# Folding the output halves of light experts on TensorE, and moving small ScalarE and VectorE operations by one weight unit, in an fp32 two-layer encoder with 2-of-8 experts

## The chip, the cores and the metric

One core of a Trainium2 chip runs the whole program; the other cores do nothing. The metric is the device time of one execution in microseconds, as the median over runs. TensorE is PE in the profile, VectorE DVE, ScalarE ACT, GpSimd POOL, SyncE SP.

## What is computed

Two encoder layers over 256 tokens of width 1024, all in fp32. Layer 0 has dilated attention, cross-attention into 256 memory rows and a dense SwiGLU; layer 1 has Fourier mixing, the same cross-attention, and then the part that this change touches: a top-2-of-8 mixture of SwiGLU experts, each 1024 to 3584 to 1024.

```python
def _moe_swiglu(h, router_w, router_b, w_gate, w_up, w_down):
    t = h.reshape(B * S, D)
    logits = (t @ router_w) + router_b
    top_logits, top_idx = lax.top_k(logits, TOP_K)
    gates = jax.nn.softmax(top_logits, axis=-1)
    combine = einsum('tk,tke->te', gates, one_hot(top_idx, N_EXPERTS))
    y = zeros_like(t)
    for e in range(N_EXPERTS):
        y = y + combine[:, e:e + 1] * _swiglu(t, w_gate[e], w_up[e], w_down[e])
    return y
```

followed by a LayerNorm of 2^0.5 * x + y.

## The kernel before

**Units.** The weights of all layers are laid out as units of 128x2048 fp32, 1 MiB each. Products of fp32 precision are made from fp32r parts: ACT copies a unit to its high part, HI (hi_expert, L817, the copy at L826), DVE subtracts to get the low part, LOD or LOE (lo_expert, L1403, at L1406), and PE multiplies three times per chunk (high by high, high by low, low by high; `three`, L1575 to L1579). An expert has 7 steps of 512 hidden columns; a step has two gate units, two up units and two down units, so 42 units per expert, 336 in all. SP loads them (load, L466, issue at L477) into 8 raw buffers, 6 called RAW and 2 called EXTRA; each load waits until the unit that was in its buffer before has its low part. HI and the low parts have 6 slots each: HI of unit k waits until PE has used unit k-6 (the semaphore `used`).

**Heavy and light experts.** The experts are sorted by their number of tokens at run time and then taken in turn: places 0, 2, 4, 6 are heavy (up to 128 tokens), places 1, 3, 5, 7 light (SMALL, L282; up to 64 tokens, HC). A heavy unit costs 12 matmuls of 128x512. For a light one the 64 tokens' high parts fill columns 0 to 63 of the stationary tile XES (later EHTS) and the same tokens' low parts columns 64 to 127, so 8 matmuls do (light_in, L1993; light_down, L2002). Output rows s and s + 64 then have to be summed: for gate and up by a matmul with FOLD, a 128x128 matrix of ones where the row and column numbers agree modulo 64 (fold_gate, L2021; fold_up, L2025).

**Rounds.** The loop `for r in range(LAG, HEAVY_STEPS)`, r = 2 to 27, stands once on each engine (ACT L950, DVE L1511, PE L2045, SP L499), with the order of the work written out by hand. Round r has 12 units from b = base(r): heavy gate b, b+1, heavy up b+2, b+3, light down b+4, b+5, light gate b+6, b+7, light up b+8, b+9, heavy down b+10, b+11. PE's order: heavy_in b, b+1; transposes of the light hidden block EH (hidden_t, L1903, at L1906); heavy_in b+2, b+3; light_down b+4, b+5; light_in b+6; transposes of the heavy hidden block; light_in b+7 to b+9; fold_gate; heavy_down b+10, b+11; fold_up. Between them ACT and DVE do small operations on 128x512 blocks: light_gate (GS copy, L919), light_up (US copy, L925), light_silu (L930), light_mult on DVE (EH, L1491), light_hidden_hi on ACT (EHTS, L934) and light_hidden_lo on DVE (L1495) after the transposes; and for the heavy expert heavy_silu (L905), heavy_mult (L1479), heavy_hidden_hi (L909) and heavy_hidden_lo (L1483). Each engine takes its list in order. On ACT the round is:

```python
hi_units(b, 2)            # then, where r % STEPS == 0, y_out of a heavy expert
hi_units(b + 2, 2)
light_hidden_hi(ls - 1)
hi_units(b + 4, 1)
heavy_silu(r, b + 2)
hi_units(b + 5, 1)
```

and at its end hi_units(b + 11, 1), light_up(ls), light_silu(ls). DVE has the same shape: two LO, light_mult, two LO, light_hidden_lo, two LO (b+4, b+5), heavy_mult, then LO of b+6 and so on.

**Rows in and out.** POOL fetches an expert's token rows from xg_rows by an indirect DMA into XGS (gather, L578, issue at L582), 128 rows for every expert; PE transposes them (gathered_half, L1865), ACT and DVE split them. When an expert is done, y_out (L843) on ACT scales its output by the gates into Y (L849), and POOL adds Y's rows to acc_rows by an indirect DMA with add (scatter_add, L585). A light expert has two output rows per token, s and s + 64. Its Y is therefore added twice, first with the indices IDXA (L593: rows 0 to 63 to their tokens, the others to spare rows behind the sum), then, when that has landed, with IDXB (L597: rows 64 to 127). Experts 0 to 6 are added in this way; the eighth goes into the last sum by a matmul. DVE makes the indices in slot_rows (L1389).

Of the kernel before, what the change touches and what calls it, by code (L numbers as in the profile page):

```python
# [5 lines left out]
def hybrid_encoder(nc, t):  # L6
# [12 lines left out]
    P = 128  # L19
# [10 lines left out]
    PW = 512  # L30
# [30 lines left out]
    CAP = P  # L61

    ctx = ExitStack()
    with ctx:
# [95 lines left out]
        IDXA = at("IDXA", [P, NE], i32, M1 + 10240)  # L160
        IDXB = at("IDXB", [P, NE], i32, M1 + 10272)
        PERM = at("PERM", [P, NE], i32, M1 + 10304)
        ROWV = at("ROWV", [P, 1], f32, M1 + 10336)
# [77 lines left out]
        y_done, sadd_done, xacc_in = sem("y_done"), sem("sadd_done"), sem("xacc_in")  # L241
        fy_done, fscat_done = sem("fy_done"), sem("fscat_done")
# [95 lines left out]
        def smalls(n):  # L338
            return sum(1 for e in SMALL if e < n)

        def ids_count(n):

            return 2 * n + 2 * smalls(n) if isinstance(n, int) and n <= NE else n * 2 + 2 * len(SMALL)

        def sadd_count(n):

            return n + smalls(n) if isinstance(n, int) and n <= NE else n + len(SMALL)
# [195 lines left out]
        def _(gp):  # L543
# [34 lines left out]
            def gather(k):  # L578
# [3 lines left out]
                gp.indirect_dma_start(XGS[:, :], None, XGD[:, :], bass.IndirectOffsetOnAxis(ap=IDX[:, k:k + 1], axis=0),  # L582
                                      bounds_check=S - 1, oob_is_err=False).then_inc(xgs_in, 16)

            def scatter_add(j):  # L585

                gp.wait_ge(y_done, 2 * (j + 1))
                if j == 0:
                    gp.wait_ge(accd_done, 16 * (TT + 1))
                else:  # L590
                    gp.wait_ge(sadd_done, 16 * sadd_count(j))
                if j in SMALL:
                    gp.indirect_dma_start(ACCD[:, :], bass.IndirectOffsetOnAxis(ap=IDXA[:, j:j + 1], axis=0), Y[:, :],  # L593
                                          None, compute_op=ALU.add).then_inc(sadd_done, 16)
                    gp.wait_ge(sadd_done, 16 * (sadd_count(j) + 1))
                rows = IDXB if j in SMALL else IDX
                gp.indirect_dma_start(ACCD[:, :], bass.IndirectOffsetOnAxis(ap=rows[:, j:j + 1], axis=0), Y[:, :], None,  # L597
# [9 lines left out]
            gp.wait_ge(sadd_done, 16 * sadd_count(NE - 1))  # L607
# [3 lines left out]
            with gp.If(n_pass > 1):  # L611
# [4 lines left out]
                gp.wait_ge(sadd_done, 16 * sadd_count(2 * NE - 1))  # L616
# [5 lines left out]
        def _(act):  # L622
# [220 lines left out]
            def y_out(j, bank=5):  # L843

                act.wait_ge(ids_done, ids_count(j + 1))
                if not (isinstance(j, int) and j == 0):
                    act.wait_ge(sadd_done, sadd_count(j) * 16)
                for half in range(2):
                    nc.scalar.activation(Y[:, half * PW:(half + 1) * PW], PS[:, bank + half], ACT.Copy,  # L849
                                         scale=CG[:, bass.ds(j, 1)]).then_inc(y_done, 1)  # L850

# [94 lines left out]
            hi_units(7, 2)  # L946
            heavy_hidden_hi(0)
            heavy_silu(1, 6)
# [1309 lines left out]
```

## Time and profile before

| what | value |
|---|---|
| median of 3 runs | 1449.54 us (1446.48 to 1450.71) |
| the profiled execution | 1448.81 us |
| its span, first to last instruction | 1447.0 us |
| granted TensorE clock, mean | 0.987 |
| PE busy | 1374.1 us, 95% of the span |
| DVE busy | 1126.6 us, 78% |
| ACT busy | 932.9 us, 64% |
| POOL busy | 62.5 us, 4% |
| HI copies of expert units, L826 | 330 at 1.91 us |
| low parts of expert units, L1406 | 330 at 2.28 us |
| loads of expert units | 336 of 1 MiB, 8.1 to 8.2 us to landing (median) |
| HBM traffic | 442.79 MB read, 8.91 MB written |

A busy share is the time in which an engine had at least one instruction running. PE's matmuls overlap one another (a 128x512 one shows 0.39 us but the next starts 0.23 us later), so PE's share says little about its peak. The expert stage takes from about 525 us to 1430 us.

### The profile page before, as it was taken

What the parts mean: (1) busy time and instruction counts of PE and PEld (TensorE: products, weight loads), DVE (VectorE), ACT (ScalarE), POOL (GpSimd) and SP (SyncE); (2) the same over time, 40 slices, a digit from 0 to 9 for tenths busy, and PEclk for the clock granted to TensorE, in tenths of its full rate; (3) what the DMA queues carried; (4) which work ended last, traced back from release to release, by engine and by line L of the source; (5) the groups of instructions that cost most, each with busy time, mean ns of one, the idle gap of its engine ahead of it and who ended that gap; (6) DMA issues with size and microseconds to landing.
All of it is one profiled execution on the core that took longest, in us unless ns stands there. A gap on an engine that the chain in (4) does not pass through costs nothing.

```text
span 1447.0 us, 15831 instructions
## 1 busy us (share of the span) xinstructions
PE 1374.1 (95%) x6104; PEld 1084.7 (75%) x6104; DVE 1126.6 (78%) x880; ACT 932.9 (64%) x769; POOL 62.5 (4%) x45
## 2 busy tenths in 40 slices
PE   8999988999999889999999999999999999999986
PEld 6888767888877678777777777777777777777764
DVE  6445567555467678998999999898999999989976
ACT  5443444444334457777877878778877778778873
POOL 0000001000000001000010100010100001100000
PEclk9999999999999989999999999999999999999998
DMA  9755415555544568999999999999999999999992
GB/s 372 261 195 176 146 42 203 202 175 188 184 155 167 194 257 327 394 402 401 370 417 390 385 421 409 385 408 405 356 422 421 400 397 402 375 408 421 408 366 85
DMA packets 65967, 451.90 MB, mean 312 GB/s; under 512 B 7655, under 2 KB 7799, under 8 KB 13537
## 3 DMA queue, kind: packets, MB, share of 16 engines
q1 hardware_dynamic: 60912, 434.20, 76.5%
q0 software_dynamic: 4976, 16.65, 4.0%
q8 instruction: 50, 0.82, 0.2%
q14 instruction: 29, 0.23, 0.0%
HBM read 442.79 MB, written 8.91 MB: 312 GB/s over the span
## 4 chain that ended last, share of the span: by engine, by line
PE 61%; DVE 28%; ACT 5%; issue 4%; DMA 1%; SPq 0%; ACTq 0%; DVEq 0%
PE PS L1577 16%; PE PS L1579 16%; PE PS L1578 16%; DVE LOE L1406 12%; DVE LOD L1406 8%; ACT HI L826 4%; PE PS L1997 2%; PE PS L1998 2%; PE PS L2027 2%; PE PS L2023 1%; PE PS L1585 1%; DVE EH L1479 1%; PE PS L1906 1%; DVE LOD L1042 1%; DMA RAW<-in_w 1%
## 5 line engine op out<-in xcount | busy, mean ns | idle before, releaser
L826 ACT ACTIVATE HI<-RAW 128x2048 fp32r<-128x2048 f32 x248 | 465.4, 1912 | 2.7 <-PE PS L1579 2.7
L1406 DVE TENSOR_TENSOR LOE<-RAW,HI 128x2048 fp32r<-128x2048 f32 x124 | 281.1, 2285 | 41.5 <-ACT HI L826 41.4
L1406 DVE TENSOR_TENSOR LOD<-RAW,HI 128x2048 fp32r<-128x2048 f32 x124 | 281.1, 2285 | 12.9 <-ACT HI L826 12.9
L1042 DVE TENSOR_TENSOR LOD<-RAW,HI 128x2048 fp32r<-128x2048 f32 x71 | 162.6, 2291 | 162.5 <-ACT HI L628 162.5
L628 ACT ACTIVATE HI<-RAW 128x2048 fp32r<-128x2048 f32 x71 | 135.9, 1914 | 196.1 <-PE PS L1579 190.8
L1997 PE MATMUL PS<-HI,XES 128*128 128x512 f32 x448 | 187.3, 418 | 29.2 <-DVE LOD L1406 17.5
L1577 PE MATMUL PS<-HI,XEH 128*128 128x512 f32 x448 | 187.6, 419 | 0.0
L1579 PE MATMUL PS<-HI,XEL 128*128 128x512 f32 x448 | 175.2, 391 | 0.0
L826 ACT ACTIVATE HI<-EXTRA 128x2048 fp32r<-128x2048 f32 x82 | 156.8, 1913 | 0.0
L1577 PE MATMUL PS<-HI,XTH 128*128 128x512 f32 (+1 forms) x384 | 149.1, 388 | 3.9 <-DVE XTL L1053 3.9
L1579 PE MATMUL PS<-HI,XTL 128*128 128x512 f32 (+1 forms) x384 | 147.4, 384 | 0.0
L1578 PE MATMUL PS<-LOD,XTH 128*128 128x512 f32 (+1 forms) x384 | 147.2, 383 | 0.0
L1997 PEld LDWEIGHTS PS<-HI,XES 128*128 128x128 f32 x448 | 84.6, 189 | 76.4 <-DVE LOE L1406 31.9
L1577 PEld LDWEIGHTS PS<-HI,XEH 128*128 128x128 f32 x448 | 84.2, 188 | 21.8 <-issue 6.0
L1579 PEld LDWEIGHTS PS<-HI,XEL 128*128 128x128 f32 x448 | 84.0, 188 | 18.4
L1406 DVE TENSOR_TENSOR LOE<-EXTRA,HI 128x2048 fp32r<-128x2048 f32 x41 | 93.6, 2282 | 3.1 <-ACT HI L826 3.1
L1406 DVE TENSOR_TENSOR LOD<-EXTRA,HI 128x2048 fp32r<-128x2048 f32 x41 | 93.7, 2286 | 2.5 <-ACT HI L826 2.5
L2016 PE MATMUL PS<-HI,EHTS 128*128 128x512 f32 x224 | 89.8, 401 | 1.9 <-DVE EHTS L1495 1.9
L1577 PE MATMUL PS<-HI,EHTH 128*128 128x512 f32 x224 | 89.5, 400 | 1.5 <-DVE LOE L1406 1.5
L1578 PE MATMUL PS<-LOE,XEH 128*128 128x512 f32 x228 | 88.9, 390 | 0.0
L1998 PE MATMUL PS<-LOE,XES 128*128 128x512 f32 x224 | 88.8, 397 | 0.0
L1998 PE MATMUL PS<-LOD,XES 128*128 128x512 f32 x224 | 88.0, 393 | 0.0
(252 smaller groups left out, 2198.6 us busy)
## 6 DMA issues: line engine op xcount, KB each, us to landing
RAW<-in_we SPq DMA_DIRECT2D x254, 1024.0 KB, 8.1
EXTRA<-in_we SPq DMA_DIRECT2D x82, 1024.0 KB, 8.2
RAW<-in_w SPq DMA_DIRECT2D x71, 1024.0 KB, 4.9
RAW<-in_w SPq DMA_DIRECT2D x3, 512.0 KB, 7.8
acc_rows<-X POOLq DMA_DIRECT2D x3, 512.0 KB, 4.4
MTF<-in_memt SPq DMA_DIRECT2D x4, 256.0 KB, 6.3
XTF<-in_xt SPq DMA_DIRECT2D x1, 1024.0 KB, 13.4
X<-in_x SPq DMA_DIRECT2D x1, 1024.0 KB, 19.2
```

Source lines behind the costliest of these rows:

```text
L628: nc.scalar.activation(HI[:, u % RD], RAW[:, u % R], ACT.Copy).then_inc(hi_done, 1)
L826: nc.scalar.activation(HI[:, split_slot(o)], raw_buf(n), ACT.Copy).then_inc(hi_done, 1)
L1042: nc.vector.tensor_tensor(LOD[:, u % RD], RAW[:, u % R], HI[:, u % RD].bitcast(f32), ALU.subtract).then_inc(lo_done, 1)
L1406: nc.vector.tensor_tensor(lo_slot(split_slot(o)), raw_buf(n), HI[:, split_slot(o)].bitcast(f32), ALU.subtract).then_inc(lo_done, 1)
L1479: nc.vector.tensor_tensor(EH[:, :], PS[:, 1], ESIG[:, :], ALU.mult).then_inc(eh_done, 1)
L1577: nc.tensor.matmul(out, xh, wh, start=first, stop=False)
L1578: nc.tensor.matmul(out, xh, wl, start=False, stop=False)
L1579: return nc.tensor.matmul(out, xl, wh, start=False, stop=last)
L1997: nc.tensor.matmul(PS[:, bank], XES[:, k0 + i, :], wh[:, i, :], start=(k0 + i == 0), stop=False)
L1998: last = nc.tensor.matmul(PS[:, bank], XES[:, k0 + i, :], wl[:, i, :], start=False, stop=(k0 + i == KC - 1))
L2016: nc.tensor.matmul(PS[:, 5 + half], EHTS[:, 2 * h + i, :], wh[:, i, cols], start=begin, stop=False)
L2027: nc.tensor.matmul(PS[:, 1], FOLD[:, :], US[:, :], start=True, stop=True).then_inc(foldu_done, 1)
```

## The change

1. **Fold of Y.** For light experts Y (still 128 rows) is multiplied with FOLD on PE (fold_y, two matmuls into PSUM banks 5 and 6, in the round of y_out, after fold_gate) and copied back to Y by ACT (y_folded, in the next round, ahead of HI of b+2). POOL then adds 64 rows once. The first light_down of the next light expert waits for the copies (`yf_done`), as it writes the same banks.
2. **64 rows.** A light gather fetches 64 rows for 128. XES's low half is made from the columns of these 64 rows. The index arrays IDXA, IDXB and ROWV go, and with them three DVE operations per light expert.
3. **One unit later.** On ACT light_hidden_hi goes behind HI of b+4, and light_up and light_silu go behind HI of the next round's b. On DVE light_hidden_lo goes behind LO of b+4. In the rounds ahead of the loop and in its first one heavy_hidden_hi(0), heavy_silu(1), heavy_mult(0) and heavy_hidden_lo(0) move by one to three units in the same way.

The order of loads and of PE's units stays as it was. The diff, without the removed tensors and the branch for a second pass:

```diff
@@ -335 +333 @@
 
         HC = CAP // 2
 
-        def smalls(n):
-            return sum(1 for e in SMALL if e < n)
-
         def ids_count(n):
 
-            return 2 * n + 2 * smalls(n) if isinstance(n, int) and n <= NE else n * 2 + 2 * len(SMALL)
-
-        def sadd_count(n):
-
-            return n + smalls(n) if isinstance(n, int) and n <= NE else n + len(SMALL)
+            return n * 2
+
+        def folds(n):
+
+            return 2 * sum(1 for e in SMALL if e < n)
 
         GATHERS = 2 * NE
 
@@ -579 +574 @@
 
                 gp.wait_ge(ids_done, ids_count(k + 1))
                 gp.wait_ge(gat_done, 2 * k)
-                gp.indirect_dma_start(XGS[:, :], None, XGD[:, :], bass.IndirectOffsetOnAxis(ap=IDX[:, k:k + 1], axis=0),
+                n = HC if k in SMALL else CAP
+                gp.indirect_dma_start(XGS[0:n, :], None, XGD[:, :], bass.IndirectOffsetOnAxis(ap=IDX[0:n, k:k + 1], axis=0),
                                       bounds_check=S - 1, oob_is_err=False).then_inc(xgs_in, 16)
 
             def scatter_add(j):
@@ -588 +584 @@
                 if j == 0:
                     gp.wait_ge(accd_done, 16 * (TT + 1))
                 else:
-                    gp.wait_ge(sadd_done, 16 * sadd_count(j))
+                    gp.wait_ge(sadd_done, 16 * j)
                 if j in SMALL:
-                    gp.indirect_dma_start(ACCD[:, :], bass.IndirectOffsetOnAxis(ap=IDXA[:, j:j + 1], axis=0), Y[:, :],
-                                          None, compute_op=ALU.add).then_inc(sadd_done, 16)
-                    gp.wait_ge(sadd_done, 16 * (sadd_count(j) + 1))
-                rows = IDXB if j in SMALL else IDX
-                gp.indirect_dma_start(ACCD[:, :], bass.IndirectOffsetOnAxis(ap=rows[:, j:j + 1], axis=0), Y[:, :], None,
+                    gp.wait_ge(yf_done, folds(j + 1))
+                n = HC if j in SMALL else CAP
+                gp.indirect_dma_start(ACCD[:, :], bass.IndirectOffsetOnAxis(ap=IDX[0:n, j:j + 1], axis=0), Y[0:n, :], None,
                                       compute_op=ALU.add).then_inc(sadd_done, 16)
 
             gp.wait_ge(xgd_done, 16 * TT)
@@ -844 +838 @@
 
                 act.wait_ge(ids_done, ids_count(j + 1))
                 if not (isinstance(j, int) and j == 0):
-                    act.wait_ge(sadd_done, sadd_count(j) * 16)
+                    act.wait_ge(sadd_done, j * 16)
                 for half in range(2):
                     nc.scalar.activation(Y[:, half * PW:(half + 1) * PW], PS[:, bank + half], ACT.Copy,
                                          scale=CG[:, bass.ds(j, 1)]).then_inc(y_done, 1)
+
+            def y_folded(n):
+
+                for half in range(2):
+                    act.wait_ge(foldy_done, folds(n) + half + 1)
+                    nc.scalar.activation(Y[:, half * PW:(half + 1) * PW], PS[:, 5 + half], ACT.Copy).then_inc(yf_done, 1)
 
             def again(e):
                 ub = e * EXP_U + (PASS_U + U_MOE)
@@ -943 +943 @@
             gathered_hi(0, 5)
             hi_units(6, 1)
             heavy_silu(0, 2)
-            hi_units(7, 2)
-            heavy_hidden_hi(0)
-            heavy_silu(1, 6)
-            hi_units(9, 1)
+            hi_units(7, 3)
             for r in range(LAG, HEAVY_STEPS):
                 b, ls = base(r), r - LAG
-                hi_units(b, 2)
+                hi_units(b, 1)
+                if r == LAG:
+                    heavy_hidden_hi(0)
+                    heavy_silu(1, 6)
+                else:
+                    light_up(ls - 1, b - 2)
+                    light_silu(ls - 1)
+                hi_units(b + 1, 1)
                 if r % STEPS == 0:
                     act.wait_ge(used, U_MOE + b)
                     y_out(heavy_of(r)[0] - 2, 2)
-                hi_units(b + 2, 2)
+                if r > LAG and light_of(ls - 1)[1] == 0 and ls > STEPS:
+                    y_folded(light_of(ls - 1)[0] - 2)
+                hi_units(b + 2, 3)
                 if r == LAG:
                     heavy_hidden_hi(1)
                     gathered_hi_small(1, 0)
                 else:
                     light_hidden_hi(ls - 1)
-                hi_units(b + 4, 1)
                 heavy_silu(r, b + 2)
                 hi_units(b + 5, 1)
                 if light_gather(r) is not None:
@@ -978 +983 @@
                     gathered_hi_half(2 * heavy_gather(r), 1, 7)
                 light_gate(ls, b + 8)
                 hi_units(b + 11, 1)
-                light_up(ls, b + 10)
-                light_silu(ls)
                 if r >= STEPS and light_gather(r + 1) is not None:
                     gathered_hi_small(light_gather(r + 1), 0)
                 if r == HEAVY_STEPS - 4:
                     slots_t()
             ls = LIGHT_STEPS - LAG
-            hi_units(END, 2)
+            hi_units(END, 1)
+            light_up(ls - 1, END - 2)
+            light_silu(ls - 1)
+            hi_units(END + 1, 1)
             act.wait_ge(used, U_MOE + END)
             y_out(NE - 2, 2)
             light_hidden_hi(ls - 1)
@@ -1390 +1397 @@
 
                 dve.wait_ge(sm_done, n + 1)
                 nc.vector.tensor_copy(CG[:, bass.ds(n, 1)], PS[:, 7, 0:1]).then_inc(ids_done, 1)
-                if isinstance(n, int) and n in SMALL:
-                    link(nc.vector.tensor_tensor(ROWV[:, :], PS[:, 7, 1:2], ROWS, ALU.add))
-                    nc.vector.tensor_copy(IDX[:, n:n + 1], ROWV[:, :]).then_inc(ids_done, 1)
-                    nc.vector.tensor_scalar(IDXA[:, n:n + 1], ROWV[:, :], TOP, TOPC, ALU.mult, ALU.add
-                                            ).then_inc(ids_done, 1)
-                    nc.vector.tensor_scalar(IDXB[:, n:n + 1], ROWV[:, :], LOW, LOWC, ALU.mult, ALU.add
-                                            ).then_inc(ids_done, 1)
-                else:
-                    nc.vector.tensor_tensor(IDX[:, bass.ds(n, 1)], PS[:, 7, 1:2], ROWB, ALU.add).then_inc(ids_done, 1)
+                nc.vector.tensor_tensor(IDX[:, bass.ds(n, 1)], PS[:, 7, 1:2], ROWB, ALU.add).then_inc(ids_done, 1)
 
             def lo_expert(ub, o):
                 n = RING[ub - U_MOE + o] if isinstance(ub, int) else slot_of(o)[0]
@@ -1410 +1409 @@
                 chunks = slice(4 * k, 4 * k + 4)
                 dve.wait_ge(xeh_done, 2 * n + k + 1)
                 nc.vector.tensor_tensor(XES[:, chunks, HC:CAP],
-                                        PS[:, 7].rearrange("p (c s) -> p c s", s=CAP)[:, :, HC:CAP],
+                                        PS[:, 7].rearrange("p (c s) -> p c s", s=CAP)[:, :, 0:HC],
                                         XES[:, chunks, 0:HC].bitcast(f32), ALU.subtract).then_inc(xel_done, 1)
 
             def gathered_lo_half(gb, k, bank):
@@ -1502 +1501 @@
             slot_rows(0)
             permute()
             slot_map(1, 1)
-            lo_units(6, 1)
+            lo_units(6, 3)
             heavy_mult(0, 4)
-            lo_units(7, 2)
-            heavy_hidden_lo(0)
             lo_units(9, 1)
             slot_rows(1)
             for r in range(LAG, HEAVY_STEPS):
                 b, ls = base(r), r - LAG
-                lo_units(b, 2)
                 if r == LAG:
+                    lo_units(b, 1)
+                    heavy_hidden_lo(0)
+                    lo_units(b + 1, 2)
                     heavy_mult(1, 8)
+                    lo_units(b + 3, 1)
                 else:
+                    lo_units(b, 2)
                     light_mult(ls - 1)
-                lo_units(b + 2, 2)
+                    lo_units(b + 2, 2)
+                lo_units(b + 4, 1)
                 if r == LAG:
                     heavy_hidden_lo(1)
                     gathered_lo_small(1, 0)
                 else:
                     light_hidden_lo(ls - 1)
-                lo_units(b + 4, 2)
+                lo_units(b + 5, 1)
                 heavy_mult(r, b + 4)
                 if light_gather(r) is not None:
                     gathered_lo_small(light_gather(r), 1)
@@ -2004 +2006 @@
                 n, p = light_of(step)
                 pe.wait_ge(etl_done, l_event(step) + 1)
                 if p == 0 and n > 1:
-                    pe.wait_ge(y_done, 2 * (n - 1))
+                    pe.wait_ge(yf_done, folds(n))
                 for h in range(2):
                     if h == 1 and up_between is not None:
                         fold_up(up_between)
@@ -2017 +2019 @@
                             last = nc.tensor.matmul(PS[:, 5 + half], EHTS[:, 2 * h + i, :], wl[:, i, cols], start=False,
                                                     stop=end)
                     last.then_inc(used, 1)
+
+            def fold_y(n):
+                pe.wait_ge(y_done, 2 * n + 2)
+                for half in range(2):
+                    nc.tensor.matmul(PS[:, 5 + half], FOLD[:, :], Y[:, half * PW:(half + 1) * PW], start=True, stop=True
+                                     ).then_inc(foldy_done, 1)
 
             def fold_gate(step):
                 pe.wait_ge(gs_copied, step + 1)
@@ -2078 +2086 @@
                 light_in(0, 1)
                 light_in(4, 1)
                 fold_gate(ls)
+                if ls > 0 and light_of(ls)[1] == 0:
+                    fold_y(light_of(ls)[0] - 2)
                 if r >= STEPS and light_gather(r + 1) is not None:
                     gathered_half(light_gather(r + 1), 0, 7)
                 if mapped(r) is not None:
```

## Rows read from the trace of the kernel before

**Rows 1.** Two cycles: us, busy PE, PEld, DVE, ACT, POOL; PEclk, DMA share, GB/s

```profile
623.45:849.87 226.42, 218.97 (x950) 169.06 (x949) 206.58 (x132) 177.57 (x135) 14.49 (x5) 1.00 1.00 395
1076.22:1301.79 225.57, 218.68 (x948) 168.75 (x947) 205.88 (x127) 177.90 (x136) 11.21 (x4) 1.00 1.01 401
```

**Rows 2.** The chain of waits, one round: start us, us, what ran

```profile
653.17 1.91 ACT HI L826
...
664.69 4.41 DVE LOE L1406 x2
684.83 1.92 ACT HI L826
```

**Rows 3.** Who waited for whom, 560 to 1370 us: total us, times, longest

```profile
ACT EHTS L934 <- PE PS L1906: 108.3, 25, 4.9
...
DVE LOE L1406 <- ACT HI L826: 39.3, 29, 1.6
ACT US L925 <- PE PS L1998: 34.9, 22, 2.5
```

**Rows 4.** ACT in order of time: start us, us; in brackets the wait ahead

```profile
646.42 1.91 ACT L826 ACTIVATE HI<-RAW 128x2048 fp32r<-128x2048 f32 x1
652.89 0.38 ACT L934 ACTIVATE EHTS<-PS 128x256 fp32r<-128x256 f32 x1 [4.56 <-PE PS L1906]
653.17 1.91 ACT L826 ACTIVATE HI<-RAW 128x2048 fp32r<-128x2048 f32 x1
```

**Rows 5.** DVE in order of time, the same round

```profile
653.30 0.42 DVE L1495 TENSOR_TENSOR EHTS<-PS,EHTS 128x256 fp32r<-128x256 f32 x1 [0.85 <-ACT EHTS L934]
655.11 2.29 DVE L1406 TENSOR_TENSOR LOE<-RAW,HI 128x2048 fp32r<-128x2048 f32 x1 [1.38 <-ACT HI L826]
...
659.61 0.68 DVE L1479 TENSOR_TENSOR EH<-PS,ESIG 128x512 f32<-128x512 f32 x1
```

**Rows 6.** PE in order of time, the same round

```profile
645.91 1.02 PE L2027 MATMUL PS<-US,FOLD 128*128 128x512 f32 x2
...
647.46 0.40 PE L1577 MATMUL PS<-HI,XEH 128*128 128x512 f32 x1
...
652.25 0.60 PE L1906 MATMUL PS<-IDN,EH 128*128 128x128 f32 x4
652.61 0.48 PE L1577 MATMUL PS<-HI,XEH 128*128 128x512 f32 x1
...
658.18 0.39 PE L2016 MATMUL PS<-HI,EHTS 128*128 128x512 f32 x1
658.41 0.39 PE L2017 MATMUL PS<-LOE,EHTS 128*128 128x512 f32 x1
...
662.64 0.47 PE L1997 MATMUL PS<-HI,XES 128*128 128x512 f32 x1 [0.67 <-DVE LOD L1406]
```

**Rows 7.** Group by line and form, 560 to 1400 us: busy us, mean ns

```profile
L849 ACT ACTIVATE Y<-PS,CG 128x512 f32<-128x512 f32 x14 | 8.8, 684 | 7.4 <-PE PS L1579 7.4
```

**Rows 8.** Stretches as in rows 1: quiet, light scatter, heavy scatter, light gather

```profile
1290.00:1360.00 70.00, 68.46 (x294) 52.64 (x293) 64.66 (x36) 54.76 (x39) 0.00 (x0) 1.00 1.01 419
795.00:825.00 30.00, 29.22 (x126) 22.40 (x125) 27.22 (x17) 25.12 (x20) 5.59 (x2) 1.00 1.02 375
712.00:732.00 20.00, 18.88 (x86) 14.96 (x84) 17.27 (x15) 17.47 (x12) 1.61 (x1) 1.00 1.02 395
741.00:761.00 20.00, 19.33 (x86) 15.35 (x85) 17.47 (x11) 15.08 (x11) 4.52 (x1) 1.00 1.01 407
```

**Rows 9.** POOL in order of time, one light scatter and the next gather

```profile
795.71 3.12 POOL L593 DMA_INDIRECT acc_rows<-Y,IDXA  x1 [49.97 <-ACT Y L849]
808.53 2.47 POOL L597 DMA_INDIRECT acc_rows<-Y,IDXB  x1 [9.71 <-DMA acc_rows<-Y,IDXA]
837.83 2.78 POOL L582 DMA_INDIRECT XGS<-xg_rows,IDX  x1 [26.82 <-DVE IDX L1401]
```

**Rows 10.** The raw weight tile RAW, 600 to 1400 us: its loads' landing

```profile
DMA to landing us min/median/max: 5.2/8.2/13.8
```

More of the change, by code:

```diff
@@ L159, in hybrid_encoder @@
         PSEL = at("PSEL", [P, NE, NE], f32, M1 + 3776)
-        IDXA = at("IDXA", [P, NE], i32, M1 + 10240)
-        IDXB = at("IDXB", [P, NE], i32, M1 + 10272)
         PERM = at("PERM", [P, NE], i32, M1 + 10304)
-        ROWV = at("ROWV", [P, 1], f32, M1 + 10336)
         XES = at("XES", [P, KC, CAP], f32r, M1 + 4096)
@@ L241, in hybrid_encoder @@
         y_done, sadd_done, xacc_in = sem("y_done"), sem("sadd_done"), sem("xacc_in")
+        foldy_done, yf_done = sem("foldy_done"), sem("yf_done")
         fy_done, fscat_done = sem("fy_done"), sem("fscat_done")
@@ L606, in _ @@
                     gather(j + 3)
-            gp.wait_ge(sadd_done, 16 * sadd_count(NE - 1))
+            gp.wait_ge(sadd_done, 16 * (NE - 1))
             gp.wait_ge(gat_done, 2 * NE)
@@ L615, in _ @@
                     gather(j + 2)
-                gp.wait_ge(sadd_done, 16 * sadd_count(2 * NE - 1))
+                gp.wait_ge(sadd_done, 16 * (2 * NE - 1))
                 gp.wait_ge(gat_done, 2 * (GATHERS + 1))
@@ L1007, in _ @@
             with act.If(n_pass > 1):
-                gathered_hi(GATHERS, 2)
                 act.wait_ge(used, U_MOE + PASS_U)
                 y_out(NE - 1)
+                y_folded(NE - 1)
+                gathered_hi(GATHERS, 2)
                 with act.Fori(0, NE) as e:
@@ L2114, in _ @@
                 pe.wait_ge(ctt_done, NE)
+                fold_y(NE - 1)
+                pe.wait_ge(yf_done, folds(NE))
                 slot_rows(NE)
```

## The prediction

> **What bounds the kernel now.** I read the utilisation by stretch first. In one cycle of seven rounds of the expert stage (226.42 us) PE is busy 218.97 us, DVE 206.58, ACT 177.57, PEclk is 1.00 and the DMA engines are busy all the time at 395 GB/s [rows 1]. All four are near full, so shares don't decide it. The chain of waits does [rows 2]: it repeats every 31.66 us (653.17 to 684.83). A HI copy on ACT (L826) releases a low-part subtraction on DVE (L1406), DVE then runs one after another until 669.1, and then PE runs until the next such HI copy. That HI copy is unit b+4 of the round. Why does it stand there? The list of waits says that ACT waits 108.3 us in 25 rounds for PE's transposes L1906 before it can write EHTS (light_hidden_hi, L934), and DVE 39.3 us for ACT's HI copies [rows 3]. ACT's order of time shows the cause [rows 4]: HI of b+3 at 646.42, then nothing, EHTS at 652.89 after 4.56 us of waiting, and only then HI of b+4, though its HI slot has been free since unit b-2 was used. DVE sits idle 0.85 us ahead of EHTS and 1.38 us ahead of LO of b+4 [rows 5]. So 2.2 us of DVE per round are lost to an order, and PE pays for it: it waits 0.67 us at b+6 [rows 6] and less at b+8 and b+9.
>
> **Prices, from rows.** PE [rows 6]: time zero is where fold_up's slot ends. fold_up starts at 645.91, and the second group of three heavy matmuls behind it at 647.46. Matmuls follow one another 0.23 us apart (658.18, 658.41), a group takes 0.69, so the fold has cost (647.46 - 0.69) - 645.91 = 0.86 us, and zero is 646.77. Transposes start at 652.25 (t = 5.48); a heavy unit of 12 matmuls is so 5.48 / 2 = 2.74, four transposes take 0.36 to the next start and 0.1 for its slow restart, 0.45. The light down units start at 658.18 (t = 11.41); a light unit of 8, at 0.227 each (2.74 / 12 = 0.228), is 1.81. PE's own work in a round: 6 x 2.74 + 6 x 1.81 + 2 x 0.86 + 2 x 0.45 = 29.9 us. DVE [rows 5]: a subtraction takes 2.2 us behind another one (4.41 for two [rows 2]) and 2.29 alone; a product EH or EHTL of 0.68 makes 0.61 in a row of them (an estimate, by the 0.08 that starts overlap).
>
> **Moved: HI and LO of b+4 ahead of EHTS.** On ACT, HI of b+2, b+3, b+4 follow one another; b+4 takes 1.8 of the 4.56 us that ACT stands idle [rows 4]. EHTS keeps its time (t = 6.12), as it waits for PE. heavy_silu and HI of b+5 come 1.8 us earlier: HI of b+5 runs 6.9 to 8.8. On DVE light_mult ends at t = 1.2; LO of b+2, b+3, b+4 run to about 7.8; EHTS's low half is done at 8.2 (before: 6.9), and PE wants it at 11.41, so that costs nothing. LO of b+5: about 8.8 to 11.0. Now heavy_mult (L1479). Before it stood at 659.61, t = 12.84, with no wait [rows 5]. It needs unit b+3 used, and PE ends that at 11.41 plus 0.17 for the drain of the last matmul, t = 11.58. So the next thing that is late is PE itself, 1.26 us earlier than DVE was. DVE idles there some 0.6 us; the wait moves there and shrinks.
>
> From there the old chain runs on: LO of b+6 12.19 to 14.5. PE ends b+5 at 11.41 + 3.62 = 15.03, so b+6 starts without its wait. b+7, with the transposes, ends at 19.1; b+8 has its LO at 18.9; b+9's LO ends 21.1, seen by PE 0.15 later, so PE waits 0.3 there and ends at 21.2 + 1.81 = 23.0, fold_gate 23.9. EHTL, then LO of b+10 ends at 23.9; PE starts it at 24.05, + 2 x 2.74 + 0.86 = 30.39. Period 30.35 to 30.4 for 31.66: **1.3 us less per round**. DVE reaches the next light_mult at 30.4 too (LO b+11, b', b'+1: 6.6 us behind 23.8), so it is even with PE. There are 25 periods from the round of r = 2 to the end of r = 27: 25 x 1.31 = 32.8 us. Bounds of this term: nothing, if PE wasn't let go, and 25 x (31.66 - 29.9) = 44 us, if every wait of PE went.
>
> **Moved: light_up and light_silu one HI later.** ACT waits 34.9 us for US in 22 rounds [rows 3]; HI of b' now fills that wait. US gets some 0.6 us later than it was, and fold_up wants it two heavy units, 5.5 us, later: nothing. DVE's wait for that HI, a part of the waits for HI goes; it is in the sum above. HI of b' in turn waits for unit b+6, used at t = 17: never late. In the first rounds (r = 2) heavy_hidden_hi(0) falls behind HI of units 9 and 10, and heavy_mult(0) behind two subtractions. PE needs them after 5.5 us of other units, so I cost it at nothing, cover PE's heavy units; without that cover it is 2 x 2.2 us once.
>
> **Added: the fold of Y.** Two FOLD matmuls of 128x512, three times (experts 1, 3, 5). The same shape is fold_up, L2027 [rows 6]; 0.86 each by the pitch above, so 3 x 1.72 = 5.2 us on PE, straight in its path. They wait for Y, written by ACT before heavy_hidden_hi, long done. y_folded on ACT is two copies, as L849 [rows 7], 1.3 us for a pair; it stands ahead of HI of b+2 in the next round, and takes it from the idle time ahead of EHTS (4.56 - 1.8 - 1.3 leaves 1.4). light_down of the next light expert waits for it at t = 11.4: done by about t = 0. If that cover is gone, 3 x 1.3 us.
>
> **Less for POOL and the DMA queues.** A light expert now adds 64 rows once, where it added 128 rows twice, one behind the other; a light gather fetches 64 of 128. The scatter used to be issued at 795.71 [rows 9]; now it waits for y_folded, some 12 us later. The first of the two used to land some 10 to 13 us on (808.53, the second's start, after a wait of 9.71). Behind it on POOL stands only the gather that was issued at 837.83 after waiting 26.82 us for its own ids. Room enough; the next Y of a heavy expert is four rounds off. DVE loses three tiny operations per light map, 0.5 us each, off the path: nothing. SP's queue is not edited, but it follows DVE's LO, so it now has to bring a round's 12 x 1.049 MB in 30.4 us, 414 GB/s. Can it? In a stretch with no indirect transfer the stream makes 419 GB/s; around a light scatter 375 over 30 us, around a heavy one 395 over 20 us [rows 8]. A cycle of before moves 395 x 226.42 = 89.4 MB [rows 1]; less 0.79 MB of scatter and 0.26 of gather it is 88.4 MB, at 419 GB/s 211 us. The light scatter costs (419 - 375) / 419 x 30 = 3.2 us of stream, a quarter of the rows 0.8; the heavy one (419 - 395) / 419 x 20 = 1.1. A light gather (407 over 20 us) costs 0.6, half of it 0.3. Together 213 us. My cycle needs 226.4 - 7 x 1.31 + 1.72 = 219. So the queue keeps up on average with 6 us to spare in 219; it is the next thing to bind. HI copies wait for no transfer now, at a median of 8.2 and a longest of 13.8 us to land [rows 10]. For single late ones I take off 0.5 us per cycle, so 1.5 us, between 0 and the 12 us that rival (a) would add.
>
> The Trainium skill (DMA: Bandwidth & Descriptors, section Where 436 GB/s comes from) speaks against the change: for transfers between HBM and SBUF the HBM side, some 358 GB/s per core, is said to bind. By that a cycle's 88.4 MB would take 247 us, and no reordering of ACT and DVE could gain anything. The trace disagrees: the kernel before moves 419 GB/s for 70 us [rows 8].
>
> **Sum.** -32.8 + 5.2 + 1.5 = -26.1 us against the profiled execution: its own time is 1448.8 us, 1447.0 of it span. 1422.7. The median of the runs is 0.7 above it: **1423.4 us**.
>
> **Rivals.**
> (a) The DMA queue binds. For: DMA busy share 1.00, and 414 GB/s wanted of 419. Against: 6 us spare per cycle by the sum above. If the light scatter still costs its 3.2 us and the stream is never better than 401 GB/s, the best full cycle of before [rows 1], a cycle takes 88.4 / 401 = 220.4, plus 2 for waits of ACT that now hold EHTS and US behind a late HI: 222.4. Gain 4 x 25 / 7 = 14: 1435. It would show as ACT waiting for a DMA at L826. By the rule of the Trainium skill cited above the queue would bind earlier still; its figure is excluded by the 419 GB/s of the trace.
> (b) The wait only changes its place, and it ends slower. Place: heavy_mult, behind PE's unit b+3. If b+3 was used at t = 12.84 or later, DVE would wait there as long as it now waits ahead of EHTS, nothing would be gained, and the Y folds would be left: + 5.2, 1454.7. PE's row at 658.18 puts that end at 11.6, so 1.26 us would have to come from somewhere. From 12.84 - 5.2 / 25 = 12.6 on it is slower than before.
> (c) The moved operations are off the path and the Y fold falls into PE's waits at b+10: 1449.5. Against it stands the chain [rows 2].
> (d) PE alone binds at 29.9 a round: 44 - 5.2 = 38.8 less, 1411. It needs LO of b+9 0.3 us and of b+10 0.15 us earlier than I make them.
>
> **How the numbers follow.** Forecast as worked out 0.62, (a) 0.20, (d) 0.08, (c) 0.05, (b) 0.05. The forecast's own range is 1416 to 1431 (the 1.31 could be 1.0 to 1.6). The range 1411 to 1438 takes in (a) and (d) and leaves (b) and (c) out, with the tails. About 0.3%, 4.3 us, is what a measurement of this kernel can tell from no change. Faster by more 0.90, within it 0.05, slower by more 0.05.
>
> **What would show it.** Right: the chain repeats every 30.4 us; no idle of DVE ahead of LO of b+4; a new wait of some 0.6 us of DVE for PE at the heavy product in each round; PE's wait at b+6 gone; a cycle of 219 us; landings of 9 to 11 us in the median. EHTS still waits for PE, but for about 2.8 us. Wrong: a period of 31.7 with DVE's wait for PE at the heavy product near 2 us, that is (b); ACT or DVE waiting for RAW or EXTRA to land, that is (a); a wait of PE for Y or for the folded Y, which I cost at nothing.

## The result, and the profile after

| | before | after |
|---|---|---|
| median | 1449.49 us, 4 runs (1446.48 to 1450.71) | **1424.15 us**, 4 runs (1423.02 to 1425.36) |
| the profiled execution, its span | 1448.81, 1447.0 us | 1423.24, 1421.4 us |
| granted clock, mean | 0.987 | 0.990 |
| PE, DVE, ACT busy | 1374.1, 1126.6, 932.9 us | 1364.3, 1123.2, 932.0 us |
| HBM read, written | 442.79, 8.91 MB | 441.74, 6.55 MB |

The ratio of the times (after by before, as in all that follows) is 0.983, with a 95% interval of 0.9817 to 0.9843: 25.3 us faster, where 26.1 were forecast.

The page of the profile gives the shares of the engines in the chain. Before it gave PE 61%, DVE 28%, ACT 5%, issue 4%; after it gives:

```profile
PE 77%; DVE 18%; ACT 3%; issue 1%; DMA 1%; SPq 0%; ACTq 0%; DVEq 0%
```

Rows of the chain after (start us, us, what ran; L2035 is fold_up, L2026 the new fold_y):

```profile
610.46 0.86 PE PS L2035 x2
...
640.88 0.86 PE PS L2035 x2
...
671.31 0.86 PE PS L2035 x2
...
792.43 1.72 PE PS L2026 x4
799.61 0.86 PE PS L2035 x2
...
891.79 0.86 PE PS L2035 x2
```

From one fold_up to the next it is now 30.42 and 30.43 us, where the chain of before repeats every 31.66 [rows 2]; seven rounds take 220.48 us (671.31 to 891.79) for 226.42 [rows 1]. The fold of Y stands whole in the chain, 1.72 us. The next rows show the engines in one ordinary round (start us, us; in brackets the wait ahead). DVE:

```profile
641.78 0.69 DVE L1490 TENSOR_TENSOR EH<-PS,ESIG 128x512 f32<-128x512 f32 x1
...
648.99 0.42 DVE L1494 TENSOR_TENSOR EHTS<-PS,EHTS 128x256 fp32r<-128x256 f32 x1
650.41 2.29 DVE L1405 TENSOR_TENSOR LOD<-EXTRA,HI 128x2048 fp32r<-128x2048 f32 x1 [1.00 <-ACT HI L820]
653.17 0.69 DVE L1478 TENSOR_TENSOR EH<-PS,ESIG 128x512 f32<-128x512 f32 x1 [0.47 <-PE PS L1581]
```

ACT:

```profile
647.70 0.38 ACT L934 ACTIVATE EHTS<-PS 128x256 fp32r<-128x256 f32 x1 [4.39 <-PE PS L1908]
647.98 0.60 ACT L905 ACTIVATE ESIG<-PS 128x512 f32<-128x512 f32 x1
648.46 1.92 ACT L820 ACTIVATE HI<-EXTRA 128x2048 fp32r<-128x2048 f32 x1
```

PE:

```profile
640.72 1.02 PE L2035 MATMUL PS<-US,FOLD 128*128 128x512 f32 x2
...
642.27 0.40 PE L1579 MATMUL PS<-HI,XEH 128*128 128x512 f32 x1
...
656.60 0.39 PE L1999 MATMUL PS<-HI,XES 128*128 128x512 f32 x1
```

Time zero of the round, found as in the prediction, is 642.27 - 0.69 = 641.58. The heavy product starts at 653.17, t = 11.59 (11.58 was forecast), and PE starts b+6 at t = 15.02 (15.03 was forecast) without the wait of 0.67 us [rows 6]. DVE has lost the 0.85 and 1.38 us that it waited ahead of EHTS and of LO of b+4 [rows 5]; in their place it waits 1.00 for HI of b+5, which now is the copy behind EHTS, and 0.47 for PE at the heavy product. The list of waits, 560 to 1345 us (total us, times, longest), says it for all rounds, and holds no wait of ACT or DVE for a transfer:

```profile
ACT EHTS L934 <- PE PS L1908: 87.9, 22, 4.9
DVE LOD L1405 <- ACT HI L820: 27.4, 30, 1.4
...
ACT XES L824 <- PE PS L1873: 17.1, 6, 3.3
...
DVE EH L1478 <- PE PS L1581: 10.4, 22, 0.5
```

The loads of RAW, 600 to 1400 us:

```profile
DMA to landing us min/median/max: 5.6/7.9/11.2
```

POOL adds a light expert's rows once, 12.7 us after Y's first copies ended (783.97 and 1.25), since it waits for y_folded (L850); before, two stood 12.8 us apart [rows 9]:

```profile
797.97 2.16 POOL L591 DMA_INDIRECT acc_rows<-Y,IDX  x1 [61.74 <-ACT Y L850]
```

**Where the 25.6 us of span came from.** fold_up's first matmuls mark the rounds. A period is the time from one fold_up to the next, and the loop has 25 of them. Their starts in the timeline of the two profiles give these sums:

| stretch | before | after | difference |
|---|---|---|---|
| start to the first fold_up | 581.67 | 578.92 | -2.75 |
| the 25 periods of the loop | 805.91 | 783.55 | -22.36 |
| the round behind them, and the next | 32.63 | 33.33 | +0.70 |
| the last fold_up to the end | 26.79 | 25.60 | -1.19 |

The 25 periods fall into two kinds. In 22 of them the gain is 1.2 us each (32.58 to 31.38, 31.66 to 30.42, 32.87 to 31.63, and so on). In the other three, rounds 9, 16 and 23, a light gather's second half is split and Y is folded: 32.53, 32.50, 32.50 before and 34.07, 34.13, 34.13 after, 1.6 us **slower** each.

The first line of the table isn't from the change. Windows of before (us, busy PE, PEld, DVE, ACT, POOL; PEclk, DMA share, GB/s) show TensorE's clock falling in the first layer and in the tail:

```profile
235.00:240.00 5.00, 3.04 (x17) 2.15 (x15) 3.52 (x7) 3.10 (x4) 1.06 (x2) 0.98 0.60 213
240.00:245.00 5.00, 4.83 (x15) 3.88 (x16) 2.92 (x3) 0.28 (x1) 0.00 (x0) 0.67 0.80 231
433.00:436.00 3.00, 2.05 (x6) 1.60 (x7) 2.79 (x3) 0.66 (x2) 0.72 (x2) 0.73 0.78 274
1400.00:1447.00 47.00, 35.68 (x123) 22.89 (x121) 32.60 (x30) 21.84 (x21) 1.19 (x2) 0.90 0.39 149
```

The same work in after:

```profile
240.00:245.00 5.00, 4.22 (x18) 3.49 (x19) 3.49 (x3) 1.56 (x2) 0.01 (x1) 1.00 0.75 229
433.00:436.00 3.00, 2.83 (x12) 2.36 (x13) 2.91 (x3) 0.00 (x0) 0.00 (x0) 1.00 0.79 290
1375.00:1421.00 46.00, 34.69 (x123) 22.17 (x121) 32.51 (x30) 21.73 (x21) 1.19 (x2) 0.95 0.38 151
```

A mean of 0.67 over 5 us is 3.3 us at the lower level of 1.2 GHz. The first two stretches lie in a layer that no edit touches. The nine profiles of this study bear it out. In four of them (before, and experiments 4, 5 and 7 below) the clock falls in the stretch at 240 us, and in three of the four (not in experiment 4) at 433 us too. With both drops the first fold_up starts at 581.67 to 582.17 us, with the first alone at 579.57, with neither at 578.41 to 579.21. Experiment 2, which has the order of before ahead of the loop and neither drop, starts it at 578.58.

### The profile page after: what moved, and what is told of

Its sections match the earlier page's. It is cut to its first block, busy times and chain, and to the rows that moved or that the text cites. A ratio compares the mean times of both kernels' runs of the same rounds, so it can differ in the third digit from the quotient of the medians.

```text
span 1421.4 us, 15846 instructions
## 1 busy us (share of the span) xinstructions
PE 1364.3 (96%) x6116; PEld 1086.9 (76%) x6116; DVE 1123.2 (79%) x868; ACT 932.0 (66%) x775; POOL 55.6 (4%) x42
## 3 DMA queue, kind: packets, MB, share of 16 engines
HBM read 441.74 MB, written 6.55 MB: 315 GB/s over the span
## 4 chain that ended last, share of the span: by engine, by line
PE 77%; DVE 18%; ACT 3%; issue 1%; DMA 1%; SPq 0%; ACTq 0%; DVEq 0%
PE PS L1579 19%; PE PS L1581 18%; PE PS L1580 18%; DVE LOE L1405 6%; PE PS L1999 5%; DVE LOD L1405 5%; PE PS L2000 5%; PE PS L2018 2%; PE PS L2019 2%; PE PS L2031 2%; PE PS L2035 1%; PE PS L1587 1%; PE PS L1908 1%; ACT HI L820 1%; DVE LOD L1049 1%
## 5 line engine op out<-in xcount | busy, mean ns | idle before, releaser
L1999 PE MATMUL PS<-HI,XES 128*128 128x512 f32 x448 | 184.0, 411 | 12.5 <-DVE LOE L1405 7.9
```

The lines of the kernel that those rows point to most:

```text
L1999: nc.tensor.matmul(PS[:, bank], XES[:, k0 + i, :], wh[:, i, :], start=(k0 + i == 0), stop=False)
```

## The experiments

All were timed against the kernel before on their own chip; its median was 1448.57 us for the first four and 1449.11 for the others. "The 25 periods" are worked out from fold_up's starts, as above.

### Experiment 1: the moves alone

The kernel before, with only the order of ACT and DVE of the change; no fold of Y, two scatters, 128 rows.

```diff
-                hi_units(b, 2)
+                hi_units(b, 1)
...
+                    light_up(ls - 1, b - 2)
+                    light_silu(ls - 1)
+                hi_units(b + 1, 1)
...
-                hi_units(b + 2, 2)
+                hi_units(b + 2, 3)
...
                     light_hidden_hi(ls - 1)
-                hi_units(b + 4, 1)
```

> The kernel before with the moved ACT and DVE operations alone; Y is not folded, 128 rows are fetched and light experts are added twice. Theory (T): the moves give 1.24 us in each of the 22 periods that hold no second half of a light gather and nothing in the other three, where ACT's copy of the gathered rows (XES) holds HI of b+6 behind PE; the whole change is that less the price of the folds. So 22 x 1.24 = 27.3 us under the kernel before, near 1422, with an ordinary period of 30.43 us, and the three light-gather periods at 32.5 as before. Since the fold then costs 3 x 1.6 = 4.8 us, this kernel should be 2 to 5 us faster than the whole change (1424.2). Rival (a), the DMA queue binds: without the saved 192 rows per light expert landings get later than 14 us behind a light scatter, ACT waits for RAW or EXTRA, the rounds behind a scatter take over 31 us, and the time is 1428 to 1435.

1421.54 us (5 runs), ratio 0.9815 (0.9802 to 0.9828). The 25 periods make 778.82, 27.1 less than before: 30.45 in an ordinary round, but 32.51, 32.54, 32.50 in rounds 9, 16, 23, as before. So all of the gain is the moves', and in three rounds they gain nothing. Its loads of RAW landed later than those of after, and ACT waited for some of them, where after has no such wait:

```profile
DMA to landing us min/median/max: 6.2/11.6/14.9
```

```profile
ACT HI L826 <- DMA RAW<-in_we: 6.2, 14, 0.7
```

With one wait for EXTRA that makes 6.8 us in 15 places (560 to 1345 us). The periods are those of after to within 0.05 us, so the waits stay off the path, but the mark of rival (a) is there.

### Experiment 2: the fold and the 64 rows alone

The change, with ACT's and DVE's order of before.

```diff
-                hi_units(b, 1)
...
+                hi_units(b, 2)
...
-                hi_units(b + 2, 3)
+                hi_units(b + 2, 2)
...
                     light_hidden_hi(ls - 1)
+                hi_units(b + 4, 1)
```

> The whole change with the order of ACT and DVE put back to that of the kernel before (y_folded still ahead of HI of b+2). Theory (T): PE's path is lengthened by the four FOLD passes, 1.6 to 1.72 us in each of three rounds, and nothing else changes: 4.8 to 5.2 us slower than before, 1454 to 1455, ordinary period 31.66. Rival (c): the folds fall into waits that PE has anyway at b+10, no difference (1449.5). Rival (e): the lighter DMA traffic is itself worth something, then it is faster than 1449.

1452.29 us (8 runs), ratio 1.0029 (1.0018 to 1.0039). Ordinary rounds take 31.66 us, as before; the three with a fold 34.06 to 34.08, 1.55 more; the 25 periods 810.63, 4.7 more. The chain holds the fold whole:

```profile
799.53 1.72 PE PS L2019 x4
```

By itself this half of the change is a loss of 0.3%, and the smaller transfers bring nothing that shows at this pace.

### Experiment 3: light_up and light_silu back at the end of the round

```diff
                 hi_units(b, 1)
...
-                    light_up(ls - 1, b - 2)
-                    light_silu(ls - 1)
                 hi_units(b + 1, 1)
...
                 hi_units(b + 11, 1)
+                light_up(ls, b + 10)
+                light_silu(ls)
```

> The whole change, but light_up and light_silu stand at the end of their round again, ahead of HI of the next b; only light_hidden_hi and light_hidden_lo stay moved. Theory (T): DVE gets its wait of 0.5 us for HI of b back, but it has 0.47 us of wait at the heavy product, so the period grows by under 0.1 us (30.43 to 30.5) and the time by 0 to 2 us. Rival (f): both moves are needed, DVE and PE are even at the next light product, so that 0.4 to 0.5 us per round are lost: 1434 to 1436.

1424.88 us (5 runs), ratio 0.9835 (0.9822 to 0.9849), periods as in after (30.44; 25 make 783.67). That move is worth nothing (783.55 in after). Its list of waits shows where the idle time went:

```profile
ACT EHTS L934 <- PE PS L1904: 64.9, 22, 3.4
...
ACT US L925 <- PE PS L1996: 28.8, 22, 2.3
```

ACT idles 1.3 us per round ahead of US (28.8 / 22) and 2.95 ahead of EHTS; with the move the first is gone and the second is 4.0 (87.9 / 22). The idle time changes its place, and no later copy comes earlier, since EHTS waits for PE in both. So the move at EHTS is enough for the gain. Its two halves, ACT's and DVE's, weren't timed apart.

### Experiment 4: XES's second copy one HI later

After's ACT in round 9, ahead of the edit:

```profile
773.11 1.92 ACT L820 ACTIVATE HI<-EXTRA 128x2048 fp32r<-128x2048 f32 x1
778.29 0.38 ACT L824 ACTIVATE XES<-PS 128x256 fp32r<-128x256 f32 x1 [3.25 <-PE PS L1873]
778.57 5.51 ACT L820 ACTIVATE HI<-RAW 128x2048 fp32r<-128x2048 f32 x3
```

and DVE behind it:

```profile
780.51 4.50 DVE L1405 TENSOR_TENSOR LOD<-RAW,HI 128x2048 fp32r<-128x2048 f32 x2 [1.38 <-ACT HI L820]
```

XES waits 3.25 us for PE's transposes of the gathered rows, which stand behind heavy unit b+3, and HI of b+6 stands behind XES: the pattern that the change took away at EHTS, once more.

```diff
                 hi_units(b + 5, 1)
+                hi_units(b + 6, 1)
                 if light_gather(r) is not None:
                     gathered_hi_small(light_gather(r), 1)
-                hi_units(b + 6, 1)
```

> The whole change, with ACT's copy of the second half of the gathered light rows (XES) behind HI of b+6 instead of ahead of it. Theory (T): in the periods of r = 9, 16 and 23 HI of b+6 no longer waits for PE's transposes behind b+3, so these periods fall from 34.07 to some 32.9 us; 3 x 1.2 = 3.6 us less, 1420.5. Rival (g): these three periods are long for another reason (the folds' place, POOL's scatter, the y copies), and nothing changes: 1424.

ACT in round 9 of this kernel:

```profile
775.67 1.92 ACT L820 ACTIVATE HI<-RAW 128x2048 fp32r<-128x2048 f32 x1
779.03 0.38 ACT L824 ACTIVATE XES<-PS 128x256 fp32r<-128x256 f32 x1 [1.45 <-PE PS L1873]
779.31 3.71 ACT L820 ACTIVATE HI<-RAW 128x2048 fp32r<-128x2048 f32 x2
```

The three periods fell from 34.07, 34.13, 34.13 to 32.61, 32.62, 32.61, the other 22 stayed, and the 25 make 779.26, 4.3 less than after. The median is 1422.22 us (5 runs), ratio 0.9817 (0.9804 to 0.9831), whose interval overlaps that of after: the 4.3 us are shown by the periods, and only in part by the medians. Its executions had a granted clock of 0.986 to 0.988, those of after 0.989 to 0.990. In the profiles the work behind the 25 periods took 61.57 us here, at a mean clock of 0.84, and 58.93 in after, at 0.91: that takes 2.6 of the 4.3 us back.

### Experiment 5: every fold of Y twice

Two more matmuls per fold, whose results the next two overwrite.

```diff
                 for half in range(2):
+                    nc.tensor.matmul(PS[:, 5 + half], FOLD[:, :], Y[:, half * PW:(half + 1) * PW], start=True, stop=True)
+                for half in range(2):
                     nc.tensor.matmul(PS[:, 5 + half], FOLD[:, :], Y[:, half * PW:(half + 1) * PW], start=True, stop=True
```

> The whole change, with every fold of Y done twice on PE (the first result is overwritten by the second, equal one). It leaves nothing out. Theory (T), the folds lie in PE's path at their full length: 3 x 1.72 = 5.2 us more than the whole change, 1429.3, and the periods of r = 9, 16, 23 go from 34.1 to 35.8. Rival (c), PE has room there: under 2 us more.

The periods are 35.81, 35.81, 35.83 in the three rounds, 1.7 more than after, and the 25 make 788.72: 5.17 more, 1.72 per fold. A fold costs PE its full length; nothing covers it. The time was 1432.06 us (4 runs), ratio 0.9882 (0.9866 to 0.9897), 7.9 above after. 3.25 of that stand ahead of the first fold_up (582.17 for 578.92), where the edit does nothing and the clock fell twice in this profile.

### Experiment 6: the same idea carried on

After, and HI of b+5 ahead of EHTS, LO of b+6 ahead of the heavy product (so DVE's 0.47 us at PE are filled), and the gathered rows' copies behind HI of b+7. The first round of the loop keeps the order of after.

```diff
-                hi_units(b + 2, 3)
...
+                    hi_units(b + 2, 4)
                     light_hidden_hi(ls - 1)
-                heavy_silu(r, b + 2)
-                hi_units(b + 5, 1)
-                if light_gather(r) is not None:
-                    gathered_hi_small(light_gather(r), 1)
-                hi_units(b + 6, 1)
+                    heavy_silu(r, b + 2)
+                    hi_units(b + 6, 2)
+                    if light_gather(r) is not None:
+                        gathered_hi_small(light_gather(r), 1)
...
-                lo_units(b + 5, 1)
...
+                    lo_units(b + 5, 2)
```

> The whole change, one unit further: on ACT light_hidden_hi behind HI of b+5, and the copies of gathered rows behind HI of b+7; on DVE heavy_mult behind LO of b+6. Theory (T): what is left of DVE's waits in a round (1.0 us for HI of b+5 and 0.5 us for PE at the heavy product) goes, LO of b+9 and b+10 are there before PE wants them, and PE alone binds, 29.9 us a round for 30.43. With the e4 gain in the light-gather rounds 22 x 0.5 + 3 x 1.7 = 16 us less than the whole change, near 1408. Rival (a), DMA: twelve units in 29.9 us are 421 GB/s, and the best the stream has shown is 419 to 421, so landings climb over 14 us, ACT waits for RAW or EXTRA, and the ordinary period stays at 30.1 or over: 1411 to 1418. Rival (h): nothing changes, since PE's path through the heavy product binds: 1422 to 1424.

**1408.30 us** (5 runs, 1406.76 to 1410.15), ratio 0.9723 (0.971 to 0.9737): better than both kernels. Ordinary rounds take 29.97 us, the 25 periods 767.07. A cycle's window and two of its waits:

```profile
660.00:880.00 220.00, 219.16 (x971) 174.77 (x971) 209.33 (x131) 181.65 (x141) 12.74 (x4) 1.00 1.01 415
```

```profile
ACT EHTS L934 <- PE PS L1917: 42.8, 18, 3.1
...
DVE EH L1494 <- PE PS L2044: 19.8, 20, 1.8
```

DVE now waits for PE's fold_up at the light product, so PE sets the pace, with 219.16 of 220 us busy. No wait of ACT or DVE for a transfer is in its list, though rival (a) of the expectation looked for one at this pace.

### Experiment 7: experiment 6 without the fold

Experiment 1's kernel with experiment 6's order: two scatters of 128 rows per light expert, gathers of 128 rows, no fold.

```diff
-                hi_units(b + 2, 3)
...
+                    hi_units(b + 2, 4)
                     light_hidden_hi(ls - 1)
...
-                lo_units(b + 5, 1)
...
+                    lo_units(b + 5, 2)
```

> e1 (the moves without fold and without 64 rows) with the further moves of e6. Theory (T): as PE loses nothing to folds, it is 4.8 us under e6 if no transfer is late. Rival (a), DMA: e1 already had a median landing of 11.6 us and a longest of 14.9; at 29.9 us a round the queue with double scatters has no room (213 us of stream plus 2.4 and more for the second scatter in a cycle of 215), ACT waits for transfers, and e7 is no faster than e6, or slower.

1413.14 us (5 runs), ratio 0.9749 (0.9735 to 0.9762): 4.8 us slower than with the fold, though PE has some 5 us less to do (1.67 per fold, by round 9: 30.47 for 32.14). The two intervals overlap by a little. The 25 periods make 770.85 for 767.07, so 3.8 us of it are the loop's; the first fold_up starts 2.6 us later in this profile, which has the two drops of the clock described above. For two cycles it runs as experiment 6 does, 29.97 us per ordinary round. Then round 17 takes 33.36, the next ones 30.48, 30.35 and 31.16, and round 24 takes 34.32. ACT in that stretch:

```profile
1047.64 1.92 ACT L826 ACTIVATE HI<-RAW 128x2048 fp32r<-128x2048 f32 x1 [1.04 <-DMA RAW<-in_we]
1050.92 1.92 ACT L826 ACTIVATE HI<-RAW 128x2048 fp32r<-128x2048 f32 x1 [1.35 <-DMA RAW<-in_we]
1052.74 0.36 ACT L934 ACTIVATE EHTS<-PS 128x256 fp32r<-128x256 f32 x1
```

Its list of waits, 560 to 1345 us, and the landing of RAW's loads:

```profile
ACT HI L826 <- DMA RAW<-in_we: 53.0, 88, 2.7
```

```profile
DMA to landing us min/median/max: 6.9/14.8/20.1
```

and a window of quiet rounds, then the kind of rows 1 again:

```profile
1270.00:1350.00 80.00, 80.00 (x353) 63.91 (x352) 77.36 (x44) 68.28 (x50) 0.00 (x0) 1.00 1.01 421
```

EHTS no longer waits for PE in the stretch; HI does, for its load. 12 x 1.049 MB in 29.97 us are 420 GB/s, and 421 is the most that the stream made in the windows of 70 us and more. So the loads that a scatter has put behind don't catch up here. By windows of 60 us the median landing is 9.4 us at 740 to 800, 14.2 at 800 to 860, behind the first light scatter, and over 14 in every window from there on; in experiment 6 it is 8.8 to 10.2 in all of them. Experiment 6 asks for the same in its ordinary rounds, but moves less in its scatters and gathers and gives the queue the time of the folds, and nobody waits. Which of the two matters more wasn't separated.

## Why the prediction was right, and where it was off

**What bound the kernel: right.** It was an order on ACT, HI of b+4 behind EHTS. Experiment 1 changes only orders and gives 27 us, and experiment 3 shows that without light_up's move none of it is lost.

**The moves' term, -32.8: too large.** This is the step that failed. It was worked out for an ordinary round and multiplied by 25. The size per ordinary round held: 31.66 to 30.42, 1.24 for 1.31, and DVE's path past PE's b+3 is what it was said to be, with 0.47 us of waiting where 0.6 were forecast. The number of rounds didn't: the three rounds with a light gather gain nothing (experiment 1: 32.51 for 32.53), since there a second copy on ACT, XES, waits for PE and holds HI of b+6. Moving it gives 4.3 us back (experiment 4). 25 x 1.31 = 32.8 should have been 22 x 1.23 = 27.1, which is what experiment 1 measured. For the same reason a cycle took 220.48 us and not 219: only six of its seven rounds gained. The rounds 9, 16 and 23 were in the trace of before, each with its own chain; the sum took them for the common one.

**Light_up's move at nothing: right for its cost, but it brings nothing either** (experiment 3), where the prediction counted a part of DVE's waits for HI as gone by it. And it is why the wait at EHTS was missed: 2.8 us were forecast, 4.39 came in the round shown, 4.0 in the mean. With US left at its place the mean is 2.95. The forecast took 1.8 us of the wait for HI of b+4 and forgot that the idle time ahead of US moves there too.

**The fold, +5.2: right in kind, 0.5 too large.** It is 1.72 per fold in the chain and 1.72 per fold when doubled, but 4.7 over all periods of experiment 2, and as much in after against experiment 1 (783.55 for 778.82). Where the 0.15 us per fold went isn't shown. y_folded on ACT and the waits for it cost nothing. The three DVE operations that fell away, priced at 0.5 us each, take 0.15 to 0.26 us in the trace of before; neither size enters the sum.

**The allowance for late transfers, +1.5: not needed.** No wait of ACT for a load in the list of after, and RAW lands in 7.9 us in the median, not in 9 to 11. The later landings were experiment 1's, 11.6, with 6.8 us of waits that lengthened no period: the smaller scatters and gathers and the fold's own 1.7 us let the queue catch up, as far as one can argue from the two.

**Rivals.** (a), the queue, was wrong here and is the next bound: its waits appear in experiment 1 and cost time in experiment 7. (b), the wait only changing its place, and slower: that needed PE to end b+3 at t = 12.6 or later, and the heavy product starts at 11.59. (c), the moves off the path and the fold in PE's waits: refuted by experiments 1 and 2. (d), PE alone at 29.9 a round: not with this change, where DVE is still 18% of the whole chain, but experiment 6 reaches it at 29.97.

**The total** came out 0.8 us from the forecast partly by luck. By the loop's own periods the change brought 22.4 us, not 26.1: the moves' term was 5.7 too large, and the fold (0.5) and the allowance (1.5) gave 2.0 of that back. 2.75 + 1.19 us of the profiled difference lie outside the periods, mostly in stretches where before's execution had a lower clock than after's. Experiment 1 against after shows the same from the other side: 4.7 us apart in their periods, 2.6 in their medians. Behind the 25 periods both do the same work; windows of experiment 1 and of after:

```profile
1357.23:1419.20 61.97, 46.05 (x151) 30.58 (x149) 39.23 (x35) 30.35 (x28) 2.75 (x3) 0.85 0.53 204
```

```profile
1362.47:1421.40 58.93, 42.62 (x151) 28.11 (x149) 39.28 (x35) 30.36 (x28) 2.75 (x3) 0.91 0.50 189
```

The 3.0 us more in this stretch, at the lower clock, take most of experiment 1's lead away. Over the nine profiles it took 58.5 to 58.6 us at a mean clock of 0.94 (three), 58.9 to 59.5 at 0.89 to 0.91 (four) and 61.6 and 62.0 at 0.84 and 0.85 (two). Whether an edit has to do with the clock there stays open.

## What to carry to other kernels

On an engine that takes its list in order, look for the small operation that waits longest for another engine, and put ahead of it every copy whose data and buffer are ready: here 27 us for no work removed. Ask whether a later copy really comes earlier by it: light_up's move only carried its idle time to the next wait (experiment 3). Then multiply the gain only by the rounds that have that pattern, and read one round of each kind, since another small operation may hold the same copy there. A change that adds 4.7 us to the bound engine and takes transfers away can be a loss at one pace (experiment 2) and a gain at the next (experiment 6 against 7); so try it again once the waits are gone.

The Trainium skill (Perfetto Trace Analysis, section Tensor Engine Instruction) says why order costs so much: ACT and DVE are "strict FIFO", and only PE can take a weight load ahead. The traces agree: HI of b+6 stands 3.25 us behind XES though it needs nothing of it, and starts as soon as it is put first (775.67, experiment 4).

## What the hardware did that was not expected

**The load queue has a sharp edge.** At 30.4 us per round loads land in 7.9 us and at 29.97 in 9.5 (experiment 6), and nobody waits. With the larger transfers and no fold they land in 11.6 at the first pace, with 6.8 us of waits (experiment 1), and in 14.8, at most 20.1, at the second, where ACT waits 53.0 us in 88 places for RAW and 16.9 in 23 for EXTRA (experiment 7). 1 MiB loads on one core reached 419 to 421 GB/s over 70 us and more, and no more than that. The runs so exclude again that this core's stream is bound at the 358 GB/s that the prediction weighed. The Trainium skill (HBM Reference, section Specifications) takes that figure as the share when both cores of a pair stream, and gives about 425 GB/s for a core that streams alone, with which the 421 agree.

**TensorE's clock fell for single short stretches in some executions and not in others, at the same work.** At 240 us it fell in four of the nine profiles, each time to a mean of 0.66 or 0.67 over 5 us. In before PE had been busy 3.04 us of 5 ahead of the drop at 240 us; after, with its clock at 1.00 throughout, did the same work there. Why it falls in the one and not in the other stays open. Up to 3.8 us between two profiles lie ahead of the first fold_up (578.41 to 582.17) and up to 3.5 behind the loop (58.52 to 61.97), and most of it goes with the clock; the periods of a loop at clock 1.00 are the finer measure.
